# Two transformer blocks on one core: six input-projection parts as one wide product and a narrow one, with halves added at eviction

### What is the reference?

```python
def first_layer(x, ...):
    h = rms_norm(x, norm_mix_pre)
    proj = h @ w_in            # 256 x 1024 times 1024 x 6484, float32
    # split into: SSM z, x, B, C, dt; forgetting attention q, k, v;
    # block attention q, k, v; sparse attention q, k, v; index q, k, weights
    ...
```

### Which lines change?

Six parts of kind "F" (11, 13, 14, 15, 16, 18) use the form of the feed-forward stage. A block has a bank of its own: eight 512-wide products of the high weights with low and high input side by side, then eight 256-wide ones of the low weights with the high input, added to the first half. ScalarE evicts the first half of the bank, and VectorE multiplies the second half by the scale and adds it. The bank is free when VectorE has added; both engines do the first block of part i in step i and the second in step i+1.

```diff
+PAIRED = (11, 13, 14, 15, 16, 18)
...
+    pair_half, pair_sum = spe, spv
...
-        order += [("in", i, n) for n in range(len(IN1[i][2]))] if i < N_IN1 else [("gate", i - N_IN1)]
+        order += [("in", i, n) for n in range(2 if i in PAIRED else 1)] if i < N_IN1 else [("gate", i - N_IN1)]
...
-    freed = [(free_a, n + 1) for n in range(len(order))]
+    pairs = {("in", i, n): 2 * PAIRED.index(i) + n + 1 for i in PAIRED for n in range(2)}
+    freed = [(pair_sum, 2 + pairs[key]) if key in pairs else (free_a, n + 1 - sum(k in pairs for k in order[:n]))
+             for n, key in enumerate(order)]
...
-        def apart_block(bank_, h, c):
+        def apart_block(bank_, h, c, m=None):
 
             hi, lo = high(l, h), low(l, h)
             for k in range(KD):
                 T.matmul(ps[:, bank_, :], hi[:, k, c:c + P], nsp[:, k, :], start=k == 0, stop=False)
+                if m is not None:
+                    between(h, m, k)
             for k in range(KD):
                 mm = T.matmul(ps[:, bank_, 0:SEQ], lo[:, k, c:c + P], nhi[:, k, :], start=False, stop=k == KD - 1)
             return mm
...
             pe.wait_ge(lo_ok, i + 1)
+            if i in PAIRED:
+                for m in range(2):
+                    if m == 1:
+                        mid(i)
+                    bank(("in", i, m))
+                    apart_block(unit["in", i, m] % 2, i, m * P, m).then_inc(full, 1)
+                return
...
+        def evict_half(i, m):
+            _, _, _, name, at_ = IN1[i][2][0]
+            act.wait_ge(full, filled["in", i, m])
+            S.activation(dst[name][:, at_ + m, :], ps[:, unit["in", i, m] % 2, 0:SEQ], ACT.Copy,
+                         scale=QSCALE.get(name, 1.0)).then_inc(pair_half, 1)
...
-                if i - 1 not in ROWS_1:
+                if i - 1 in PAIRED:
+                    evict_half(i - 1, 1)
+                elif i - 1 not in ROWS_1:
                     evict(i - 1)
             hi(i + 3)
+            if i in PAIRED:
+                evict_half(i, 0)
...
+        def add_half(i, m):
+            _, _, _, name, at_ = IN1[i][2][0]
+            out = dst[name][:, at_ + m, :]
+            dve.wait_ge(pair_half, 3 + pairs["in", i, m])
+            V.scalar_tensor_tensor(out, ps[:, unit["in", i, m] % 2, SEQ:2 * SEQ], QSCALE.get(name, 1.0), out,
+                                   ALU.mult, ALU.add).then_inc(pair_sum, 1)
...
+            if i - 1 in PAIRED:
+                add_half(i - 1, 1)
             lo(i + 2)
+            if i in PAIRED:
+                add_half(i, 0)
```

More of the change, by code:

```diff
@@ L142 @@
     "gpost_in": 64, "par_in": 48, "small_in": 96, "sgw_in": 320,
-    "w_small": 368, "tr_ps": 8, "full": 42, "half_used": 44, "par_ps": 1, "few_ps": 1, "cum_ps": 5, "cb_ps": 1,
+    "w_small": 368, "tr_ps": 8, "full": 48, "half_used": 44, "par_ps": 1, "few_ps": 1, "cum_ps": 5, "cb_ps": 1,
     "xs_ps": 1, "dec_ps": 8, "ix_ps": 1, "y_ps": 1, "qk_ps": 12, "yt_ps": 4, "pt_ps": 6, "o_ps": 6, "pr_ps": 16,
-    "out_used": 3, "mix_ps": 2, "dn_ps": 2, "in_ms": 4, "hi_ok": 87, "nhi_ok": 8, "free_a": 42, "spe": 3,
+    "out_used": 3, "mix_ps": 2, "dn_ps": 2, "in_ms": 4, "hi_ok": 87, "nhi_ok": 8, "free_a": 36, "spe": 15,
     "silu_ok": 2, "cb_ok": 1, "dec_ok": 8, "ix_rl": 1, "ex_ok": 12, "yt_out": 1, "pt_a": 6, "ot_ok": 6,
     "sig_ok": 4, "yh_ok": 4, "mh_ok": 4, "ssq_ok": 6, "ms_ok": 6, "fg_free": 11, "hh_ok": 11, "xn_ok": 8,
-    "nlo_ok": 8, "lo_ok": 87, "pad_ok": 2, "par_ok": 1, "spv": 2, "lcat_ok": 5, "cum_ok": 2, "free_v": 10,
+    "nlo_ok": 8, "lo_ok": 87, "pad_ok": 2, "par_ok": 1, "spv": 14, "lcat_ok": 5, "cum_ok": 2, "free_v": 10,
     "rope_ok": 10, "xs_ok": 1, "sc_ok": 2, "msq_ok": 1, "mx_ok": 12, "yt_ok": 1, "pn_ok": 12, "pt_v": 6,
@@ L420, in first_block @@
     for i in range(4, N_IN1 + N_GATE1):
-        order += [("in", i, n) for n in range(len(IN1[i][2]))] if i < N_IN1 else [("gate", i - N_IN1)]
+        order += [("in", i, n) for n in range(2 if i in PAIRED else 1)] if i < N_IN1 else [("gate", i - N_IN1)]
     unit = {key: u for u, key in enumerate(order)}
-    freed = [(free_a, n + 1) for n in range(len(order))]
+    pairs = {("in", i, n): 2 * PAIRED.index(i) + n + 1 for i in PAIRED for n in range(2)}
+    freed = [(pair_sum, 2 + pairs[key]) if key in pairs else (free_a, n + 1 - sum(k in pairs for k in order[:n]))
+             for n, key in enumerate(order)]
     filled = {key: n + 1 for n, key in enumerate(order)}
     used = [(half_used, 1), (full, 2), (half_used, 2), (full, 4)]
-    used += [(half_used, 3 + ROWS_1.index(i)) if i in ROWS_1 else (full, filled["in", i, len(IN1[i][2]) - 1])
+    used += [(half_used, 3 + ROWS_1.index(i)) if i in ROWS_1 else (full, filled["in", i, 1 if i in PAIRED else 0])
              for i in range(4, N_IN1)]
@@ L507, in sync @@
                     t, to = dst[name][:, at_:at_ + n, :], (swap0, swap1)[r % 2][:, 0:n, :]
-                    sp_.wait_ge(*freed[unit["in", src, 0]])
+                    sp_.wait_ge(*freed[unit["in", src, 1 if src in PAIRED else 0]])
                     if r >= 2:
@@ L907, in qk @@
                 pe.wait_ge(ix_rl, 1)
-                pe.wait_ge(*freed[unit["in", 13, 0]])
+                pe.wait_ge(*freed[unit["in", 13, 1]])
             else:
```

### What does the profiler show before the change?

One profiled execution on the slowest core, in us unless ns is written; L12 is line 12 of the kernel. 1 busy time (PEld: TensorE's weight loads), 2 busy tenths in 40 slices (PEclk: granted clock), 3 DMA queues, 4 the chain that ended last, 5 costly groups with the idle time before them and its releaser, 6 DMA issues. The chain is left out here.

```text
span 2181.7 us, 31492 instructions
## 1 busy us (share of the span) xinstructions
PE 2162.1 (99%) x13360; PEld 1868.4 (86%) x13360; DVE 1475.0 (68%) x1624; ACT 1115.5 (51%) x1395; POOL 44.7 (2%) x46
## 2 busy tenths in 40 slices
PE   8999999999999999999999999999999999999998
PEld 7998888888999888888898888988889888898887
DVE  6778677655768868666678777456557877745654
ACT  5555565454564564545466535444446653544442
POOL 0000000000000000000000100000000010000000
PEclk9999999999999999999999999999999999999999
DMA  8555564655654556556564444456556444445652
GB/s 276 168 166 169 173 231 155 212 194 170 197 183 155 161 204 204 176 191 215 161 195 136 149 142 162 150 165 194 191 171 202 135 145 146 158 152 164 194 193 76
DMA packets 248754, 380.80 MB, mean 175 GB/s; under 512 B 22495, under 2 KB 158693, under 8 KB 248614
## 3 DMA queue, kind: packets, MB, share of 16 engines
q1 hardware_dynamic: 248614, 378.78, 53.8%
HBM read 372.26 MB, written 1.05 MB: 171 GB/s over the span
## 5 line engine op out<-in xcount | busy, mean ns | idle before, releaser
L3457 DVE TENSOR_TENSOR b_wlo<-b_ring,b_whi 128x2048 fp32r<-128x2048 f32 (+2 forms) x168 | 379.3, 2262 | 106.7 <-ACT b_whi L3121 106.0
L1416 DVE TENSOR_TENSOR a_wlo<-a_ring,a_whi 128x2048 fp32r<-128x2048 f32 (+1 forms) x173 | 392.6, 2273 | 73.2 <-ACT a_whi L1145 72.8
L3121 ACT CAST b_whi<-b_ring 128x2048 fp32r<-128x2048 f32 (+2 forms) x168 | 318.1, 1893 | 200.7 <-PE ps L3096 76.0
L1145 ACT CAST a_whi<-a_ring 128x2048 fp32r<-128x2048 f32 (+1 forms) x173 | 328.7, 1901 | 150.5 <-PE ps L1022 45.2
L649 PE MATMUL ps<-a_nsp,a_whi 128*128 128x256 f32 x1120 | 202.4, 283 | 0.0
L649 PEld LDWEIGHTS ps<-a_nsp,a_whi 128*128 128x128 f32 x1120 | 174.5, 192 | 0.1
L2528 PE MATMUL ps<-b_whi,b_nsp 128*128 128x512 f32 x512 | 170.8, 400 | 0.0
L787 PE MATMUL ps<-a_whi,a_nsp 128*128 128x512 f32 x512 | 162.2, 392 | 0.0
L649 PE MATMUL ps<-a_nsp,a_wlo 128*128 128x256 f32 x560 | 160.2, 286 | 0.0
L659 PE MATMUL ps<-a_nsp,a_whi 128*128 128x512 f32 x576 | 144.5, 393 | 0.0
L659 PEld LDWEIGHTS ps<-a_nsp,a_whi 128*128 128x128 f32 x576 | 103.7, 189 | 18.7
(11 more groups left out here) (609 smaller groups left out, 4438.3 us busy)
## 6 DMA issues: line engine op xcount, KB each, us to landing
a_ring<-in_w_in SPq DMA_DIRECT2D x49, 1024.0 KB, 5.5
b_ring<-in_w_in SPq DMA_DIRECT2D x46, 1024.0 KB, 5.2
a_ring<-in_w_ffn_in SPq DMA_DIRECT2D x44, 1024.0 KB, 5.1
a_ring<-in_w_gate SPq DMA_DIRECT2D x32, 1024.0 KB, 5.4
b_ring<-in_w_up SPq DMA_DIRECT2D x32, 1024.0 KB, 5.7
b_ring<-in_w_down SPq DMA_DIRECT2D x32, 1024.0 KB, 4.9
a_ring<-in_w_ffn_out SPq DMA_DIRECT2D x22, 1024.0 KB, 5.0
a_ring<-in_w_branch SPq DMA_DIRECT2D x16, 1024.0 KB, 5.1
```

Of the source, the lines that this page charges most:

```text
L1145: nc.scalar.copy(high(l, h), raw(l, h)).then_inc(hi_ok, 1)
L1416: nc.vector.tensor_tensor(low(l, h), raw(l, h), high(l, h).bitcast(F32), ALU.subtract).then_inc(lo_ok, 1)
L3121: nc.scalar.copy(high(l, h), raw(l, h)).then_inc(hi_ok, 1)
L3457: nc.vector.tensor_tensor(low(l, h), raw(l, h), high(l, h).bitcast(F32), ALU.subtract).then_inc(lo_ok, 1)
```

### How long did it take before?

| what | value |
| --- | --- |
| time, median of 3 runs | 2183.69 us (2183.04 to 2183.79) |
| the profiled execution's own time | 2183.84 us |
| its span in the profile | 2181.7 us |
| TensorE busy | 2162.1 us (99%) |
| VectorE busy | 1475.0 us (68%) |
| ScalarE busy | 1115.5 us (51%) |
| TensorE idle in 60 to 220 us | 0 (busy 40.00 in each 40 us) |
| VectorE busy in 100 to 140 us, in 140 to 180 us | 24.85 us, 34.37 us |
| granted TensorE clock, share of full speed | 0.999 |

### What did the forecast say?

The prediction took TensorE to set the pace: 3.1 us of new waits less 0.96 us of product saving a layer, put at plus 2.2, or 4.4 us in two layers, giving 2188.1 us, range 2182.5 to 2192.0.

### What happened to the run time?

The kernel needs nearly the same time, 0.15% more.

| | before | after |
| --- | --- | --- |
| time, median of the runs compared on one chip (22 each) | 2183.57 us (2182.80 to 2184.57) | 2186.86 us (2186.14 to 2187.56) |
| ratio, 95% interval | | 1.0015 [1.0009, 1.0022] |
| span of the profile | 2181.7 us | 2184.8 us |

What follows compares the result with a forecast made beforehand.

Steps and rivals of the forecast that it cites:

- The saving of the products: TensorE, each changed block: 2.88 us for 24 products becomes 2.80 us for 16, saving 0.08 us a block, 0.96 us a layer.
- VectorE is held up by 3 us in step 18: VectorE, step 18: waiting for part 18's first half, eviction and addition hold it until about 133.6 us; maxima 3 us later.
- The bank of part 18 comes late: TensorE, middle of part 19: bank free near 142.3 us, wanted at about 140.5 us, some 2 us of waiting.
- The transposes of y wait as well: TensorE, before the transposes of y: 0.7 us more waiting, as y's normalisation stands behind the additions on VectorE.
- 0.4 us before the decay products of part 14: TensorE, ahead of the decay products in part 14: about 0.4 us of waiting.
- The sum: TensorE, per layer: 3.1 us lost, 0.96 us gained, plus 2.2 us; 4.4 us in two layers.
- The three waits: TensorE, at part 18's bank, the transposes of y and part 14's decay products: together 3.1 us lost a layer.
- The strongest way to the other side: VectorE reaches the maxima early enough that no bank is waited for; only the product saving remains, 2181.8 us.

### Why was the prediction right?

The forecast was slower, 2188.1 us, 4.4 us over the kernel before; measured were 2186.86 us, 3.3 us over it. Of the three outcomes it is "within 0.2%" (chance 0.43) that came, at 0.15%, and not "slower" (0.49): the forecast itself lay on the border between them, at 0.20%. The main cause: in step 18 VectorE now stands still until the first block of part 18 is multiplied and evicted, because the new addition for that block comes in its program order ahead of a rope, the gating of y and the maxima of the attention scores. TensorE pays for it twice, by the bank of part 18 that part 19 wants and by the normalised y that its transposes want, 2.50 us in each of two layers. Shown by the same instructions in another order: with that addition moved behind the maxima, the kernel took 2181.60 us in place of 2186.86.

- **The saving of the products is small: right.** The prediction had 2.88 us for a block of 24 products and 2.80 us for the 16 of the new form, 0.08 us a block and 0.96 us a layer. Measured is a block of 2.79 us. With four parts changed alone, TensorE gets from the state scores in part 12 (products of the SSM branch) to the transposes of y behind part 19 in 0.54 us less; 0.14 us of a new wait ahead of the decay products (below) is taken off in that, so the eight blocks save 0.68 us. With all six changed and the addition moved, the ten blocks in the stretch save 0.66 + 0.14 = 0.80 us, 0.08 us each, which makes 0.96 us for the twelve of a layer. Two 256-wide products start 0.12 us apart and a 512-wide one has 0.23 us, so a pair made into one gives 0.01 us. The Trainium skill's page "TensorE: Matmul & The Clock Gate", in its section on the back-to-back issue gap, gives, for the isolated gap, 262 cycles for a width of 256 and 518 for 512; at 2.4 GHz the estimate from these is 109 and 216 ns, and 0.02 us for a block. This trace agrees on the direction, but its starts are 0.12 and 0.23 us apart, at a granted clock of 0.999 of full speed, and its block saves 0.08 us.
- **VectorE is held up by 3 us in step 18: right.** The prediction had the rope begin at about 133.6 us instead of 130.64, and the maxima 3 us late. Measured, VectorE sits idle for 2.71 us and adds for 0.42, and the rope begins 3.1 us behind where it could (132.48 us against 129.35). The sum was made on the times of the kernel before; in the new kernel TensorE and VectorE both get there more than a microsecond sooner, so each event comes earlier than forecast, and the length of the delay is nearly the same.
- **The bank of part 18 comes late: right, the size partly by luck.** Some 2 us of waiting were forecast; the trace has 1.73 us of idle time, or 1.88 us more between two starts than the usual 0.23. The forecast had the bank free near 142.3 us and wanted at about 140.5, which is 1.8 us; but the middle of the two rows that it took (138.08 and 143.55) is 140.8, which leaves 1.5 us. The two roundings happened to lead toward the measured size. With the second half evicted before the exponentials the wait fell to 0.38 us and the kernel took 2183.99 us, so ScalarE's order was a link of this chain, as the prediction said.
- **The transposes of y wait as well: right in kind, smaller.** 0.7 us were forecast, without a working; 0.32 us of idle time was measured, 0.48 us more between two starts.
- **0.4 us before the decay products of part 14: too high.** These are products of the SSM branch in the middle of part 14's first block; the 0.4 us had no working. They start 0.69 us after the pair of products before them, and the second set of them, in part 15, which had nothing to wait for, 0.55 us: 0.14 us. The cause is of the same kind: the addition for part 13's first block, for which VectorE sat idle 1.68 us, stands ahead of the work whose last instruction (96.52 us, 0.68 us long) the profile names as what the decay products waited for; TensorE goes on at 97.25 us. Moving that addition was not tried.
- **The sum.** Forecast were 3.1 us lost and 0.96 gained in a layer, which is 2.14 and was written as 2.2. Measured are 2.64 us lost (2.50 by the kernel with the moved addition, and the 0.14 us which that kernel keeps) and 0.96 gained, 1.68 us a layer or 3.4 us in two, against 3.3 us in the times. The three waits together were put half a microsecond a layer too high; nothing else was missed that the times would show.
- **The strongest way to the other side** was that no bank would be waited for and only the product saving would be left, 2181.8 us. That is what the kernel with the moved addition comes to, at 2181.60 us; the change as it stands doesn't.
- **The amount of added work is not the cause.** With four of the six parts changed, 13 to 16, the kernel took 2182.41 us and TensorE did not wait around part 19; with parts 11 and 18 alone it took 2187.73 us, more than with all six. Between the state scores in part 12 and the transposes of y the two come to -0.54 and +2.35 us, and their sum is the whole change's +1.84 us within 0.03.

### What carries over to other kernels?

Where engines go through their work in program order, the cost of a new instruction is less its own time than the time at which its input is ready: put ahead of work whose input is ready sooner, it moves all of that back; put behind that work, here behind the maxima, it cost TensorE neither of the two long waits. For each new wait, look for what stands behind it on that engine and when TensorE wants it; here one addition of 0.42 us in the wrong place cost six times its length, while the additions of four other parts cost 0.14 us a layer together. And a saving of 0.08 us a block, 0.96 us a layer, is lost to a single wait of 1.9 us: compare the products' distance from start to start, not their number.

### What did the runs show of the hardware?

- A wait of TensorE costs more than its idle time: behind the idle 1.73 us the first start-to-start distance was 0.34 us (141.26 to 141.60) in place of 0.23, and two idle times of 1.73 and 0.32 us a layer went with 2.50 us of TensorE's time. Part of this is how idle time is counted: it begins at the end of the last product, 0.39 us after its start (139.15 to 139.54), where without the wait the next would have started after 0.23.
- TensorE's stretch from the state scores in part 12 to the transposes of y behind part 19 repeats within 0.04 us between the two layers in every kernel (56.83 and 56.83 us before; 58.67 and 58.67 after; 56.29 and 56.33 with parts 13 to 16 alone; 59.18 and 59.17 with 11 and 18 alone; 56.17 and 56.15 with the moved addition; 57.30 and 57.28 with the earlier eviction), though the runs of one kernel scatter over more than a microsecond. Changes of half a microsecond, lost in the times, can be read from it.
